# A hybrid attention, Fourier and conv-FFN encoder on one core: where a unit's turned probabilities are copied, when the last query tile is built, and how the value products are grouped

## Chip, cores, metric

The kernel runs on one core of a Trainium2 chip. The metric is the device time of one execution in microseconds. Two batches of 512 tokens with 1024 channels go through one encoder layer with shared weights.

## The reference, cut to what matters

```
def windowed_gqa(q, k, v, rel_table, sink):      # 8 heads of 64, 2 key heads, |q-k| <= 128
    for each block i of 128 queries, keys start-128 .. start+256:
        logits = q_blk @ k_blk.T * scale + bias          (masked outside the window)
        m      = maximum(max(logits), sink)
        p      = exp(logits - m)
        probs  = p / (sum(p) + exp(sink - m))
        out    = probs @ v_blk

x   = layer_norm(x)
h   = x @ w_in                                   # q | k | v | fourier columns
mix = concat(rms_norm(windowed_gqa(...)), rms_norm(fourier_mix(...))) @ w_o
x   = layer_norm(ALPHA * x + mix)
x   = layer_norm(ALPHA * x + conv_ffn(x))        # 1024 -> 2 x 2816 -> 1024
```

## The kernel before

Almost every product is made of three TensorE matmuls over a high part and a low part of each operand (helper `mm3`, L792 to L794). ScalarE writes the high parts, VectorE the low ones. The program is one hand-written instruction stream for each engine, and the streams meet only through semaphores. What an engine executes next is what stands next in its own stream. The order of the streams is thus the schedule.

The change lies in the attention stage. Its work is cut into 16 **units**, n = 0 to 15. A unit is one block of 128 queries of one batch and one key head, so four query heads, j = 0 to 3. Units 2e and 2e+1 are **pair** e, the two key heads of one block. The blocks come in the order of `PAIRS`: (0,0), (1,0), (0,1), (1,1), (2,0), (2,1), (3,0), (3,1) as (block, batch). Blocks 0 and 3 see two key blocks (logits 256 wide), blocks 1 and 2 see three (384 wide). Units 0, 1, 4, 5, 12, 13, 14, 15 thus have two key blocks, the others three.

A unit goes through these steps:

- TensorE `scores(n, j)` (L998, L999): the logits of head j go into one of three PSUM banks, by turns. Score number s = 4n+j waits until `logits` number s-3 has been read.
- VectorE `logits(n, j)` (L1510): adds the bias, keeps the row's extreme, writes `prob`, frees the bank.
- ScalarE `exp(n, j)` (L2098), in place, with row sums.
- GpSimd `normalise(n)` (L710, L713): reciprocal of the sums, four scalings of `prob`.
- TensorE `turn_probs(n, i)` (L1021): four transposes of key block i into PSUM bank 3+i, which must have been emptied of unit n-1.
- The copy to `pT`: VectorE `probs_out(n, 0)` and `probs_out(n, 1)` (L1518), ScalarE `probs_third(n)` for the third block.
- TensorE `weigh_pair(e, blocks)` (L1042): probabilities times values, for both units of pair e. Each of its fp32 matmuls has two records in the trace, so a key block of a pair has four records.
- ScalarE `attn_high(e)` and VectorE `attn_low(e)` (L1298, tile `mal`) split the result; ScalarE also squares it and GpSimd sums the squares (`attn_squares`). The result of pair e goes to PSUM bank 6 + e % 2, so `weigh_pair(e)` waits for e-1 of these `attn_low`.

The three loops over n run two units ahead: iteration n holds `scores(n+2, 0..3)` on TensorE, `logits(n+2, 0..3)` on VectorE and `exp(n+2, 0..3)` on ScalarE, and between them the transposes and copies of unit n. In TensorE's iteration n the order is scores 0, scores 1, turn 0, scores 2, turn 1, scores 3, turn 2 (three blocks only), then the value products. In iterations 14 and 15 no scores are left; `out_four(0)` and `out_four(1)`, the first products with `w_o` (12 matmuls each), stand at their heads. They need `wo_low(0, k)` (L1529), which VectorE makes in the iterations behind those of `WO_UNITS`, n = 4, 5, 11 and 13.

Before the loop stand the projections of `w_in`. The last one, tile 11 (the last query tile, `project(11, 0)` and `project(11, 1)`, 12 matmuls each), is split: the first half stands ahead of the loop and the second half at the head of iteration 1. ScalarE's `proj_high(11)` stands at the head of iteration 1 and VectorE's `proj_low(11)` (L1354) in iteration 1 between `logits(3, 1)` and `logits(3, 2)`. The scores of unit 4 are the first to need it.

VectorE's iteration n reads, before the change: logits 0, logits 1, (n = 1: `proj_low(11)`), logits 2, logits 3, (odd n from 5 on: `attn_low((n-5)//2)`), (n = 4, 5, 11, 13: a `wo_low`), `probs_out(n, 0)`, `probs_out(n, 1)`; the `attn_low` and `wo_low` thus stand ahead of the copies. The value products of pair e stand at the end of two iterations: all its key blocks but the last at n = 2e+2, the last at n = 2e+3.

Of the kernel before, what the change touches and what calls it, by code (L numbers as in the profile page):

```python
# [36 lines left out]
UNITS = NSEQ * TB * KV  # L37
# [34 lines left out]
WO_UNITS = (3, 4, 10, 12)  # L72


def key_blocks(blk):
    return [kb for kb in (blk - 1, blk, blk + 1) if 0 <= kb < TB]
# [98 lines left out]
def build(nc, x_prompt, x_sample, ln_in_g, ln_in_b, rel_table, w_in, attn_sink, w_fourier, g_attn,  # L175
# [171 lines left out]
    with ExitStack() as ctx:  # L347
# [441 lines left out]
        def _(pe):  # L789
# [75 lines left out]
            def project(j, h):  # L865
                b, i = divmod(j, TILES)
                bank = 4 + j % 2
                if h == 0:
                    if j >= 2:
                        if (j - 2) % TILES == VTILE:  # L870
                            pe.wait_ge(vst_ready, (j - 2) // TILES + 1)
                            if j > TILES:
                                pe.wait_ge(vz_out, 2)
                        else:
                            pe.wait_ge(qk_lo, qk_count(j - 2))
                pe.wait_ge(st_lo_done, 2 * j + h + 1)
                for k in range(4 * h, 4 * h + 4):
                    last = mm3(ps[:, bank, :], st_hi[:, j % 2, k, :], st_lo[:, j % 2, k, :], xh[b][:, k, :], xl[b][:, k, :],
                               k == 0, k == KT - 1)
                if h:  # L880
                    last.then_inc(proj_ps, 1)
# [89 lines left out]
            def four_square_sums():  # L971
                pe.wait_ge(sqf_done, 6)
                pe.wait_ge(four_out, 3 * 7)
                pe.wait_ge(const_set, 3)
                for t in range(TT):
                    q = t % TB * P
                    last = pe.matmul(ps[:, 6, t:t + 1], sqN[:, t // TB, q:q + P], ones[:], start=True, stop=True)
                last.then_inc(ss_ps, 1)
# [42 lines left out]
                    last = pe.transpose(ps[:, 3 + i, j * P:(j + 1) * P], prob[:, n % 3, j, 1 + i * P:1 + (i + 1) * P], ident[:])  # L1021
                last.then_inc(pt_ps, 1)

            def weigh_pair(e, blocks):


                blk, b = PAIRS[e]
                kbs = key_blocks(blk)
                if e == 0:
                    pe.wait_ge(vz_out, 2)  # L1030
                    pe.wait_ge(var_mix, 1)
                elif e == 1:
                    pe.wait_ge(mf_lo, 8)
                    pe.wait_ge(sq_done, 8)
                elif blocks[0] == 0:
                    pe.wait_ge(o_sq, e - 1)
                    pe.wait_ge(o_lo, e - 1)
                for i in blocks:
                    turned(2 * e + 1, i)
                    for kv in range(KV):  # L1040
                        n, rows = 2 * e + kv, slice(kv * HD, (kv + 1) * HD)
                        last = pe.matmul(ps[rows, 6 + e % 2, :], vz[b][:, kbs[i], rows], pT[n % 4 // 2][:, n % 2, i, :],  # L1042
                                         start=i == 0, stop=i == len(kbs) - 1)
                if blocks[-1] == len(kbs) - 1:
                    last.then_inc(pv_done, 1)

            def out_four(g):
                t, h = GROUPS[g]
# [72 lines left out]
            scores(1, 3)  # L1121
            project(11, 0)
            four_square_sums()

            for n in range(UNITS):
                if n == 1:
                    project(11, 1)
                if n >= UNITS - 2:
                    out_four(n - UNITS + 2)
                for j in range(GRP):  # L1130
                    if n + 2 < UNITS:
                        scores(n + 2, j)
                    if 1 <= j <= len(key_blocks(unit(n)[0])):
                        turn_probs(n, j - 1)
                if n >= 2:
                    blocks = range(len(key_blocks(PAIRS[n // 2 - 1][0])))
                    weigh_pair(n // 2 - 1, blocks[-1:] if n % 2 else blocks[:-1])
            weigh_pair(UNITS // 2 - 1, range(2))
            out_four(2)
            out_attn(0)  # L1140
            attn_square_sums()
# [152 lines left out]
        def _(dve):  # L1294
# [49 lines left out]
            def proj_low(j):  # L1344
                b, i = divmod(j, TILES)
                dve.wait_ge(qk_hi, qk_count(j))
                if i == KTILE:
                    for kv in range(KV):
                        rows = slice(kv * HD, (kv + 1) * HD)
                        lo_part(kl[b][rows, kv, :], ps[rows, 4 + j % 2, :], kh[b][rows, kv, :], qk_lo)  # L1350
                else:
                    for kv in range(KV):
                        own, rows = slice(kv * HD, (kv + 1) * HD), slice((1 - kv) * HD, (2 - kv) * HD)
                        last = dve.scalar_tensor_tensor(out=qs[b][kv][rows, i - 2, :], in0=ps[own, 4 + j % 2, :], scalar=QK_SCALE,  # L1354
                                                        in1=f32(qs[b][kv][own, i - 2, :]), op0=ALU.mult, op1=ALU.subtract)
                    last.then_inc(qk_lo, 1)
# [157 lines left out]
            def probs_out(n, i):  # L1514
                dve.wait_ge(pt_ps, pt_before(n) + i + 1)
                if n >= 4:
                    dve.wait_ge(pv_done, (n - 4) // 2 + 1)
                dve.tensor_scalar(pT[n % 4 // 2][:, n % 2, i, :], ps[:, 3 + i, :], 1.0, None, ALU.mult).then_inc(pt_out, 1)  # L1518

            def attn_low(e):  # L1520
                blk, b = PAIRS[e]
                dve.wait_ge(o_sq, e + 1)
                cols = slice(blk * P, (blk + 1) * P)
                lo_part(mal[b][:, :, cols], ps[:, 6 + e % 2, :].rearrange("p (j q) -> p j q", j=GRP), mah[b][:, :, cols], o_lo)

            def wo_low(p, k):
                dve.wait_ge(wo_hi, 4 * p + k + 1)
                gain = V_GMIX + (4 if p % 2 == 0 else 0) + k
                dve.scalar_tensor_tensor(out=wol[p][:, k, :], in0=wor[p][:, k, :], scalar=vec[:, gain:gain + 1], in1=f32(woh[p][:, k, :]),  # L1529
                                         op0=ALU.mult, op1=ALU.subtract).then_inc(wo_lo, 1)  # L1530
# [17 lines left out]
            for n in range(UNITS):  # L1548
                for j in range(GRP):
                    if n + 2 < UNITS and j < 2:  # L1550
                        logits(n + 2, j)
                    if n == 1 and j == 1:
                        proj_low(11)
                    if n + 2 < UNITS and j == 1:
                        logits(n + 2, 2)
                        logits(n + 2, 3)
                    if j == 1 and n >= 5 and n % 2:
                        attn_low((n - 5) // 2)
                    if j == 1 and n - 1 in WO_UNITS:
                        wo_low(0, WO_UNITS.index(n - 1))  # L1560
                    if 1 <= j <= 2:
                        probs_out(n, j - 1)
                if n == UNITS - 1:
                    for k in range(4):
                        wo_low(1, k)
                    attn_low(UNITS // 2 - 2)
# [342 lines left out]
        def _(act):  # L1909
# [39 lines left out]
            def proj_high(j):  # L1949
                b, i = divmod(j, TILES)  # L1950
                act.wait_ge(proj_ps, j + 1)
                if j == 10:
                    act.wait_ge(mf_lo, 8)
                src = ps[:, 4 + j % 2, :]
                if i == KTILE:
                    for kv in range(KV):
                        rows = slice(kv * HD, (kv + 1) * HD)
                        copy(kh[b][rows, kv, :], ps[rows, 4 + j % 2, :], qk_hi)
                elif i == VTILE:
                    copy(vst[:], src, vst_ready)  # L1960
                else:
                    copy(qs[b][0][0:HD, i - 2, :], ps[0:HD, 4 + j % 2, :], None, QK_SCALE)
                    copy(qs[b][1][HD:P, i - 2, :], ps[HD:P, 4 + j % 2, :], qk_hi, QK_SCALE)
# [164 lines left out]
            exp(1, 2)  # L2128
            exp(1, 3)
            for n in range(UNITS):  # L2130
                if n == 1:
                    proj_high(11)
                for j in range(GRP):
                    if n + 2 < UNITS:
                        exp(n + 2, j)
                    if j == 2 and len(key_blocks(unit(n)[0])) == 3:
                        probs_third(n)
                if n >= 4 and n % 2 == 0:
                    attn_high(n // 2 - 2)
                if n in WO_UNITS:  # L2140
                    wo_high(0, WO_UNITS.index(n))
                elif n == UNITS - 1:
                    for k in range(4):
                        wo_high(1, k)
                    attn_high(UNITS // 2 - 2)
# [246 lines left out]
```

## Time and profile before

| | us |
|---|---|
| median of 3 runs | 962.49 |
| lowest, highest | 962.41, 963.23 |
| the profiled execution, its own time | 963.37 |
| span of that execution in the trace | 961.6 |
| TensorE busy in the span | 944.0 (98%) |
| VectorE busy | 786.2 (82%) |
| ScalarE busy | 471.7 (49%) |
| GpSimd busy | 282.2 (29%) |

All times in the text are from the span's start. The profiled execution took 0.88 us longer than the median, and 1.77 us of it lie outside the span. The attention loop takes the stretch from 152.9 to 221.9 us. Matmul records overlap, since a matmul's duration reaches to its modelled end: what a run of matmuls costs is read from the start of the first to the start of what stands next on the engine.

### The profile page before, as it was taken

What the parts mean: (1) busy time and instruction counts of PE and PEld (TensorE: products, weight loads), DVE (VectorE), ACT (ScalarE), POOL (GpSimd) and SP (SyncE); (2) the same over time, 40 slices, a digit from 0 to 9 for tenths busy, and PEclk for the clock granted to TensorE, in tenths of its full rate; (3) what the DMA queues carried; (4) which work ended last, traced back from release to release, by engine and by line L of the source; (5) the groups of instructions that cost most, each with busy time, mean ns of one, the idle gap of its engine ahead of it and who ended that gap; (6) DMA issues with size and microseconds to landing.
All of it is one profiled execution on the core that took longest, in us unless ns stands there. A gap on an engine that the chain in (4) does not pass through costs nothing.

```text
span 961.6 us, 12084 instructions
## 1 busy us (share of the span) xinstructions
PE 944.0 (98%) x4402; PEld 773.6 (80%) x4402; DVE 786.2 (82%) x1147; ACT 471.7 (49%) x706; POOL 282.2 (29%) x257
## 2 busy tenths in 40 slices
PE   7999999999999999999999999999999999999996
PEld 6888887667888788888888888888888888888885
DVE  5666488987886899889798888898888699977798
ACT  5575467868014664554455445445545754333200
POOL 2300327993940000010010001100000199990032
PEclk9999999999999999999999999999999999999999
DMA  8245153928031136365555464654527886564212
GB/s 312 83 87 175 22 132 136 304 45 305 10 144 43 67 91 160 79 164 132 121 142 134 100 172 100 142 148 105 153 66 262 339 340 232 190 229 171 96 66 109
DMA packets 110811, 142.06 MB, mean 148 GB/s; under 512 B 21164, under 2 KB 72320, under 8 KB 110753
## 3 DMA queue, kind: packets, MB, share of 16 engines
q1 hardware_dynamic: 104352, 129.69, 40.6%
q0 software_dynamic: 5184, 9.44, 7.2%
q10 hardware_dynamic: 1216, 2.17, 0.7%
q8 instruction: 35, 0.57, 0.2%
q14 instruction: 24, 0.19, 0.1%
HBM read 112.18 MB, written 47.97 MB: 167 GB/s over the span
## 4 chain that ended last, share of the span: by engine, by line
PE 93%; DVE 4%; issue 2%; DMA 1%; ACT 0%; POOL 0%; SPq 0%; DVEq 0%
PE ps L792 28%; PE ps L794 28%; PE ps L793 28%; PE ps L1042 2%; PE ps L1021 2%; DVE bn L1301 1%; DVE acc L1862 1%; PE ps L998 1%; PE ps L1154 1%; PE ps L999 1%; DMA acc<-in_x_prompt 1%; PE ps L827 1%; DVE pT L1518 0%; DVE prob L1510 0%; DVE mv L1305 0%
## 5 line engine op out<-in xcount | busy, mean ns | idle before, releaser
L792 PE MATMUL ps<-db_hi,ga_hi 128*128 128x512 f32 x252 | 98.0, 389 | 0.0
L793 PE MATMUL ps<-db_lo,ga_hi 128*128 128x512 f32 x252 | 98.0, 389 | 0.0
L794 PE MATMUL ps<-db_hi,ga_lo 128*128 128x512 f32 x252 | 98.0, 389 | 0.0
L792 PE MATMUL ps<-x1h,wa_hi 128*128 128x512 f32 x192 | 75.6, 394 | 0.0
L794 PE MATMUL ps<-x1h,w_lo 128*128 128x512 f32 x192 | 74.8, 389 | 0.0
L2220 ACT ACTIVATE hc<-U,taps 128x512 f32<-128x512 f32 x60 | 48.7, 813 | 53.1 <-DVE U L1697 41.5
L793 PE MATMUL ps<-x1l,wa_hi 128*128 128x512 f32 x192 | 74.7, 389 | 0.0
L737 POOL TENSOR_TENSOR acc<-acc,gain_bc 128x1024 f32<-128x1024 f32 x12 | 40.5, 3374 | 84.6 <-ACT bias_bc L1912 84.6
L2225 ACT ACTIVATE hc<-hc 128x512 f32<-128x512 f32 x44 | 27.9, 633 | 71.3 <-DVE hc L1714 71.3
L1912 ACT ACTIVATE ga_hi<-ga_raw 128x1536 fp32r<-128x1536 f32 x21 | 31.3, 1490 | 62.0 <-DMA db_raw<-in_w_down 28.8
L1298 DVE TENSOR_TENSOR ga_lo<-ga_raw,ga_hi 128x1536 fp32r<-128x1536 f32 x21 | 48.5, 2310 | 9.9 <-ACT ga_hi L1912 9.9
L793 PEld LDWEIGHTS ps<-db_lo,ga_hi 128*128 128x128 f32 x252 | 47.3, 188 | 9.9
L794 PEld LDWEIGHTS ps<-db_hi,ga_lo 128*128 128x128 f32 x252 | 47.3, 188 | 9.8
L792 PEld LDWEIGHTS ps<-db_hi,ga_hi 128*128 128x128 f32 x252 | 47.3, 188 | 9.8
L1298 DVE TENSOR_TENSOR w_lo<-w_raw,wa_hi 128x512 fp32r<-128x512 f32 (+1 forms) x64 | 54.9, 884 | 0.0
L1912 ACT ACTIVATE wa_hi<-w_raw 128x1024 fp32r<-128x1024 f32 x44 | 46.4, 1062 | 15.8 <-DVE w_raw L1615 15.4
L764 POOL DMA_DIRECT2D ts_scratch<-ts_scratch x9 | 7.3, 812 | 154.6 <-DVE gated L1724 154.6
L760 POOL DMA_DIRECT2D ts_scratch<-in_w_down x9 | 7.6, 842 | 143.8 <-DVE gated L1726 143.8
L1912 ACT ACTIVATE U<-ps 128x512 f32<-128x512 f32 x60 | 35.6, 594 | 25.2 <-PE ps L794 25.1
L1710 DVE SCALAR_TENSOR_TENSOR hc<-U,taps,hc 128x511 f32<-128x511 f32 x60 | 43.2, 748 | 5.5 <-ACT hc L2220 5.5
L1714 DVE SCALAR_TENSOR_TENSOR hc<-U,taps,hc 128x511 f32<-128x511 f32 x60 | 43.3, 749 | 1.4
L794 PEld LDWEIGHTS ps<-x1h,w_lo 128*128 128x128 f32 x192 | 36.0, 188 | 7.5
(314 smaller groups left out, 2892.5 us busy)
## 6 DMA issues: line engine op xcount, KB each, us to landing
w_raw<-in_w_up SPq DMA_DIRECT2D x44, 512.0 KB, 4.9
ga_raw<-gs_scratch SPq DMA_DIRECT2D x21, 768.0 KB, 4.6
ts_scratch<-in_w_down SPq DMA_DIRECT2D x12, 768.0 KB, 14.9
gs_scratch<-gsum SPq DMA_DIRECT2D x9, 1024.0 KB, 4.5
db_raw<-ts_scratch SPq DMA_DIRECT2D x12, 768.0 KB, 6.2
db_raw<-in_w_down SPq DMA_DIRECT2D x9, 768.0 KB, 6.5
ts_scratch<-in_w_down POOLq DMA_DIRECT2D x18, 256.0 KB, 5.1
gs_scratch<-gated SPq DMA_DIRECT2D x9, 512.0 KB
```

The source lines that it names most:

```text
L737: chain.mark(pool.tensor_tensor(dst, dst, gain_bc[:], ALU.mult))
L792: pe.matmul(out, whi, xhi, start=start, stop=False, skip_group_check=onto)
L793: pe.matmul(out, whi, xlo, start=False, stop=False, skip_group_check=onto)
L794: return pe.matmul(out, wlo, xhi, start=False, stop=stop, skip_group_check=onto)
L1021: last = pe.transpose(ps[:, 3 + i, j * P:(j + 1) * P], prob[:, n % 3, j, 1 + i * P:1 + (i + 1) * P], ident[:])
L1042: last = pe.matmul(ps[rows, 6 + e % 2, :], vz[b][:, kbs[i], rows], pT[n % 4 // 2][:, n % 2, i, :], start=i == 0, stop=i == len(kbs) - 1)
L1298: dve.tensor_tensor(out, full, f32(hi), ALU.subtract).then_inc(done, 1)
L1710: chain.mark(dve.scalar_tensor_tensor(out=hc[:, part, b, 1:SEQ], in0=src[:, 0:SEQ - 1], scalar=tap(v, part, 0), in1=hc[:, part, b, 1:SEQ], ...
L1714: dve.scalar_tensor_tensor(out=hc[:, part, b, 0:SEQ - 1], in0=src[:, 1:SEQ], scalar=tap(v, part, 1), in1=hc[:, part, b, 0:SEQ - 1], op0=AL ...
L1912: ins = act.activation(out, in_, ACT.Copy, scale=scale) if scale != 1.0 else act.activation(out, in_, ACT.Copy)
L2220: act.activation(hc[:, part, b, :], src, ACT.Identity, bias=taps[:, 1, col + 2 * FT:col + 2 * FT + 1], scale=taps[:, 0, col + 2 * FT:col + ...
L2225: act.activation(hc[:, 0, b, :], hc[:, 0, b, :], ACT.Gelu).then_inc(gelu_done, 1)
```

## The change

Three things are moved. No instruction is added or removed.

- VectorE: the two copies `probs_out(n, 0)` and `probs_out(n, 1)` stand directly behind the four logits of the iteration. `attn_low` and `wo_low` come after them.
- The last query tile: `project(11, 1)` stands ahead of the loop; `proj_low(11)` and `proj_high(11)` stand at the end of iteration 0, behind `logits(2, 3)` and the copies of unit 0, and behind `exp(2, 3)`.
- TensorE: `weigh_pair(e)` does all key blocks of the pair in one run at the end of iteration n = 2e+2. Odd iterations have none; the last pair follows the loop as before.

```
-            def weigh_pair(e, blocks):
+            def weigh_pair(e):
...
-                elif blocks[0] == 0:
+                else:
                     pe.wait_ge(o_sq, e - 1)
                     pe.wait_ge(o_lo, e - 1)
-                for i in blocks:
+                for i in range(len(kbs)):
                     turned(2 * e + 1, i)
...
-                if blocks[-1] == len(kbs) - 1:
-                    last.then_inc(pv_done, 1)
+                last.then_inc(pv_done, 1)
...
             four_square_sums()
+            project(11, 1)
             for n in range(UNITS):
-                if n == 1:
-                    project(11, 1)
...
-                if n >= 2:
-                    blocks = range(len(key_blocks(PAIRS[n // 2 - 1][0])))
-                    weigh_pair(n // 2 - 1, blocks[-1:] if n % 2 else blocks[:-1])
-            weigh_pair(UNITS // 2 - 1, range(2))
+                if n >= 2 and n % 2 == 0:
+                    weigh_pair(n // 2 - 1)
+            weigh_pair(UNITS // 2 - 1)
...                                              (VectorE)
-                    if n == 1 and j == 1:
-                        proj_low(11)
                     if n + 2 < UNITS and j == 1:
                         logits(n + 2, 2)
                         logits(n + 2, 3)
-                    if j == 1 and n >= 5 and n % 2:
-                        attn_low((n - 5) // 2)
-                    if j == 1 and n - 1 in WO_UNITS:
-                        wo_low(0, WO_UNITS.index(n - 1))
                     if 1 <= j <= 2:
                         probs_out(n, j - 1)
+                if n == 0:
+                    proj_low(11)
+                if n >= 5 and n % 2:
+                    attn_low((n - 5) // 2)
+                if n - 1 in WO_UNITS:
+                    wo_low(0, WO_UNITS.index(n - 1))
...                                              (ScalarE)
-                if n == 1:
-                    proj_high(11)
                 for j in range(GRP):
                     if n + 2 < UNITS:
                         exp(n + 2, j)
                     if j == 2 and len(key_blocks(unit(n)[0])) == 3:
                         probs_third(n)
+                if n == 0:
+                    proj_high(11)
```

## Rows read from the trace of the kernel before

**Rows 1.** Windows: length, busy by engine (instructions), granted clock, DMA share, GB/s

```profile
150.00:210.00 60.00, 57.02 (x353) 40.67 (x353) 52.39 (x153) 45.37 (x136) 55.11 (x96) 1.00 0.53 176
300.00:915.00 615.00, 615.00 (x2733) 507.92 (x2732) 527.66 (x654) 303.00 (x363) 130.31 (x70) 1.00 0.52 155
955.00:961.60 6.60, 0.00 (x0) 0.00 (x0) 3.94 (x8) 0.00 (x0) 0.99 (x1) 0.71 0.41 159
```

**Rows 2.** Waits of TensorE, 150 to 222 us: total, times, longest

```profile
PE ps L1021 <- DVE pT L1518: 2.0, 3, 0.8
```

**Rows 3.** Timeline of TensorE, around iteration 3: start, duration, instruction, [idle before]

```profile
166.11 0.38 PE L998 MATMUL ps<-kh,q 128*128 128x256 f32 x1
...
168.18 0.60 PE L1021 MATMUL ps<-ident,prob 128*128 128x128 f32 x4
168.70 1.08 PE L1042 MATMUL ps<-pT,vz 128*64 128x512 f32 x4
169.71 0.44 PE L998 MATMUL ps<-kh,q 128*128 128x384 f32 x1
```

**Rows 4.** Timeline of VectorE, then of TensorE: iterations 5 and 6

```profile
177.81 0.74 DVE L1529 SCALAR_TENSOR_TENSOR wol0F<-wor0F,vec,woh0F 128x512 fp32r<-128x512 f32 x1
178.47 1.28 DVE L1518 TENSOR_SCALAR pT<-ps 128x512 f32<-128x512 f32 x2
...
179.30 0.63 PE L1021 MATMUL ps<-ident,prob 128*128 128x128 f32 x4 [0.76 <-DVE pT L1518]
```

**Rows 5.** Timelines of ScalarE, VectorE and TensorE: iterations 0 to 2

```profile
156.14 0.62 ACT L2098 ACTIVATE prob<-prob,negm 128x385 f32<-128x385 f32 x1
...
158.21 1.20 ACT L1912 ACTIVATE q<-ps 64x512 fp32r<-64x512 f32 x2 [1.36 <-PE ps L794]
...
155.48 0.62 DVE L1510 CUSTOM_DVE_ANT_0 prob<-ps,bias,nsink 128x384 f32<-128x384 f32 x1 [0.16 <-PE ps L999]
...
159.86 1.39 DVE L1354 SCALAR_TENSOR_TENSOR q<-ps,q 64x512 fp32r<-64x512 f32 x2
161.28 0.62 DVE L1510 CUSTOM_DVE_ANT_0 prob<-ps,bias,nsink 128x384 f32<-128x384 f32 x1
...
158.01 0.33 PE L998 MATMUL ps<-kh,q 128*128 128x384 f32 x1
...
161.96 0.39 PE L998 MATMUL ps<-kh,q 128*128 128x256 f32 x1 [0.15 <-DVE negm L1510]
```

**Rows 6.** Timeline of TensorE: iteration 9 and the last scores of iteration 10

```profile
191.15 0.44 PE L998 MATMUL ps<-kh,q 128*128 128x384 f32 x1
...
193.10 0.42 PE L998 MATMUL ps<-kh,q 128*128 128x384 f32 x1
...
193.53 0.60 PE L1021 MATMUL ps<-ident,prob 128*128 128x128 f32 x4
...
196.76 0.36 PE L998 MATMUL ps<-kh,q 128*128 128x256 f32 x1
```

**Rows 7.** Timeline of VectorE: the end of iteration 9 and the start of iteration 10

```profile
194.28 0.69 DVE L1298 TENSOR_TENSOR mal<-ps,mah 128x512 fp32r<-128x512 f32 x1
...
196.08 0.47 DVE L1510 CUSTOM_DVE_ANT_0 prob<-ps,bias,nsink 128x256 f32<-128x256 f32 x1
```

**Rows 8.** Timelines of TensorE, then VectorE: iteration 13 to behind the last pair

```profile
207.52 0.39 PE L998 MATMUL ps<-kh,q 128*128 128x256 f32 x1
...
215.37 0.50 PE L792 MATMUL ps<-woh0F,mfh 128*128 128x512 f32 x1
...
218.24 1.04 PE L1021 MATMUL ps<-ident,prob 128*128 128x128 f32 x8
219.20 2.79 PE L1042 MATMUL ps<-pT,vz 128*64 128x512 f32 x12
...
221.93 0.50 PE L792 MATMUL ps<-woh0F,mfh 128*128 128x512 f32 x1
...
218.87 1.29 DVE L1518 TENSOR_SCALAR pT<-ps 128x512 f32<-128x512 f32 x2 [1.58 <-PE ps L1021]
```

## The prediction

> **What bounds the kernel now.** I read the windows first. From 300 to 915 us TensorE is busy in all 615 us [rows 1], so whatever the attention stage gains or loses ahead of it arrives undiminished at the end. In the stage itself, 150 to 210 us, TensorE is busy 57.02 of 60 us, GpSimd 55.11 and VectorE 52.39 [rows 1]: three engines close to their limits. The waits say who makes TensorE idle there: mostly copies to pT that come late, 2.0 us in three waits [rows 2]. The timelines say why: the copy stands behind `wo_low` and `attn_low` at 178.47, and the transposes start at 179.30, after 0.76 us of idleness [rows 4]. So a copy placed earlier is a sound idea for that wait. The question is what then comes late.
>
> **The prices.** TensorE: a value run of four records takes 168.70 to 169.71, 1.01 us [rows 3]; one of twelve takes 219.20 to 221.93, 2.73 us [rows 8]. Four further records thus cost 0.86, and one of eight 1.87. A value run behind transposes starts 0.52 after them [rows 3]. The last scores (384 wide) to the transposes behind them: 193.10 to 193.53, 0.43 [rows 6]; for 256 wide I estimate 0.32, narrower by the ratio of the streamed columns in the 0.18 us of one matmul. VectorE: attn_low and two copies take 194.28 to 196.08, so 1.80, each 0.60 [rows 7]. A `wo_low` takes 177.81 to 178.47, 0.66 [rows 4]. Releases: the logits that start at 161.28 let TensorE go at 161.96, 0.68 later [rows 5] (0.55 for 256 wide, an estimate: that operation is 0.13 shorter). A copy that starts at 178.47 lets it go at 179.30, 0.83 later [rows 4].
>
> **Part 1, grouping the value products.** Seven odd iterations (3 to 15) had a run of their own; that of iteration 15 ran into the last pair's. Six runs go. A run behind transposes costs a start 0.52 instead of 0.35 behind them, and 1.01 instead of 0.86: 0.32, with the slower first scores behind it about 0.34. TensorE's own work falls by 6 x 0.34 = 2.0 us. The work moves, though: an even iteration now ends with up to 2.73 us of value products (before: 1.87), an odd one with none.
>
> **Part 2, the cycle that this creates.** VectorE can only begin the logits of an odd iteration when TensorE leaves the even iteration's value run. In iteration 9 the first scores start at 191.15, and the four logits end at 194.28, 3.13 later [rows 6, 7]. Then come two copies and attn_low, 1.80, in the old or the new order. Only then come the logits of the next iteration, at 196.08 [rows 7], and scores 3 of that even iteration must wait for the first of them, since three banks are all there are. With 0.55 for the release that is 196.63, and scores 3 start at 196.76 [rows 6]. **The kernel before is exactly balanced here, with 0.1 us to spare.** That this balance held was due to the 0.86 to 1.01 us of value products in the odd iteration, which kept TensorE busy meanwhile. After the change TensorE arrives about 1 us earlier at scores 3, waits, and then has a longer value run ahead of the scores that VectorE needs. The copies' new place does nothing for it: the sum ahead of the next logits is the same.
>
> So from the start of an odd iteration's scores to the next such start:
> - iterations 7 to 9: 3.13 + 1.80 + 0.68 + 0.43 + 0.52 + 2.73 = 9.3.
> - 5 to 7, with a `wo_low` and pair 2 of two blocks: 3.13 + 1.80 + 0.66 + 0.68 + 0.43 + 0.52 + 1.87 = 9.1.
> - 9 to 11, iteration 10 being 256 wide: 3.13 + 1.80 + 0.55 + 0.32 + 0.52 + 2.73 = 9.05.
> - 11 to 13, all 256 wide (logits end after 3.13 - 4 x 0.14 = 2.57), a `wo_low`, no third block (0.35 from scores 3 to the run): 2.57 + 1.80 + 0.66 + 0.55 + 0.35 + 2.73 = 8.65.
> - 3 to 5 has no attn_low yet. There the copies end after 2.57 + 1.20, logits and release 0.68 make 4.45; TensorE gets to scores 3 at about the same time by its own work, and 0.55 + 2.73 follow: 7.75.
>
> These sum to 43.85. Before, iteration 3 started at 166.11 and iteration 13 at 207.52, 41.41 [rows 3, 8]. **The loop costs +2.45.** In this sum the removed waits and the 0.34 a run are already in.
>
> **Part 3, the last query tile.** TensorE does the same work up to 158.0 in either order, so iteration 1 starts at 158.0 in both [rows 5]. But VectorE now gets the scores of unit 2 behind the projection: its logits(2, 3) start not at 155.48 [rows 5] but about half a us after the last scores of iteration 0, at 158.1. The copies of unit 0 start at 158.65 and 159.25, and the first transposes of iteration 1, due at 158.7, wait until 159.5 (+0.83). ScalarE's exp follows the logits by 0.66 and takes 0.62 (155.48, 156.14 [rows 5]), so proj_high starts at 159.4 and is done after 1.20 [rows 5]. VectorE starts proj_low at 160.6, idle for 0.75 before it, and logits(3, 0) 1.42 later (159.86 to 161.28 [rows 5]), at 162.05. Scores (3, 3) wait for that until 162.73. Then VectorE has four logits of 0.54 and a copy ahead of TensorE: logits(3, 3) end at 164.2, the transposes of unit 2 start at 165.0, and two scores, two more transposes and a value run of eight records bring iteration 3 to 168.8. Before: 166.11 [rows 3]. **+2.7**, of which 0.86 is the value block that came along from iteration 3. GpSimd's normalise is not late here: unit 2 has its exp by 159.4. For this part the bounds are +1.7 (if the wait for proj_low costs only what is beyond the old waits of iteration 1) and +3.2.
>
> **Part 4, the end.** From iteration 13 on: scores 3 leave at 1.6, the VectorE logits end after 2.57, and the two copies, attn_low and wo_low(0, 3) after 5.0; released at 5.15. out_four(0) reaches its fourth quarter at 1.95 + 2.15 = 4.1, so a wait of 1.05. Before, the value run of iteration 13 and a `wo_low` ahead of the copies covered it. out_four(0) ends at 5.85, eight transposes take 0.96 (218.24 to 219.20), the eight records of pair 6 take 1.87, out_four(1) 2.87 (215.37 to 218.24) [rows 8]: 11.55. Then the transposes of unit 15. VectorE's copy follows 0.63 behind their start (218.24, 218.87 [rows 8]), and two copies. And `weigh_pair(7)` waits for six attn_low: attn_low(5), which stood ahead of these copies, now stands behind them. 11.55 + 0.63 + 1.20 + 0.83 = 14.2, where the transposes alone would end at 12.5. With 1.87 the end is at 16.05; before it was 221.93 - 207.52 = 14.41 [rows 8]. Before, the last block of pair 6 covered the copy's wait. **+1.65.** Everything else that is moved (SyncE's load of `w_o` and its weight copies, which start 2.4 us earlier once tile 11 is projected) has no one waiting for it in this stage.
>
> **Sum.** 2.7 + 2.45 + 1.65 = 6.8 us. The profiled execution would go from 963.37 to 970.2, its span from 961.6 to 968.4. It took 0.88 longer than the median, so the median goes from 962.49 to **969.3**.
>
> **The rivals.**
> *Only TensorE's own work counts.* Then the runs give 2.0 and the three waits for copies 2.0: 962.5 - 4.0 = 958.5, faster. For it speaks that TensorE is busy 95% of the stage [rows 1]. It decides if VectorE reaches the logits of an even iteration before TensorE gets to scores 3, that is, if the cycle has about 1 us of slack; the rows give it 0.1 [rows 6, 7]. Chance 0.07.
> *The loop absorbs it, only the ends lose.* If GpSimd, at 92% [rows 1], and not VectorE sets the pace of the loop before, the lengthened VectorE cycle could use its slack and the loop would take what it took: 962.5 + 2.7 + 1.65 = 966.8. Against it: no wait of TensorE in the stage is put down to GpSimd, while VectorE's copies hold it three times [rows 2]. Chance 0.1.
> *Gains and losses cancel.* The start costs its lower bound, the end only the copy's 0.5, and the loop gains the removed runs: 962.5 + 1.7 + 0.5 - 2.0 = 962.7, no difference. Chance 0.06.
> *The clock falls.* TensorE now waits 0.85 and 2.1 us within 5 us in iteration 1 and about 1 us in each even iteration. The granted clock is 1.00 throughout the stage with its waits up to 0.85, and falls (0.71 on average) only in the last 6.6 us, where TensorE has no work at all [rows 1]. If it fell to its lower level of 1.2 GHz in iteration 2, the 4.5 us of TensorE work there would take twice as long: 969.3 + 4.5 = 973.8. Chance 0.04. The Trainium skill, TensorE: Matmul & The Clock Gate, section "A second HAM failure mode: psum-queue depth-cycling", speaks against the change here: it tells of a kernel cycling through PSUM banks whose short idle moments between groups of matmuls made the clock swing. This trace has such moments and a steady clock; by that rule the result would be this rival's.
>
> **How the numbers follow.** The forecast has 0.73, with its own range 967 to 971 (the bounds of part 3, and 0.2 for each of the five periods). Slower by over 0.2% (about what a measurement of this kernel can tell from no change) hold the forecast, the absorbed loop and the clock: 0.87. Within 0.2%: 0.06. Faster: 0.07. The range goes from 965.5 to 971.5, taking in the absorbed loop.
>
> **What the profile will show.** TensorE waits for `negm` (logits) before scores 3 of iterations 6, 8, 10 and 12, 0.5 to 1.2 us each, and for about 2 us in iteration 1. The waits for pT in the even iterations do not vanish (0.4 to 0.8 each), since logits end late. A wait of 1 us for `wol0F` inside out_four(0), and of 1.1 to 1.6 for `mal` before the last pair. Value runs of 8 and 12 records only. The odd iterations' scores start 9.1 to 9.3 apart. Wrong I am if VectorE idles as long before the logits of even iterations as now, or if no wait for `negm` shows.

## The result and the profile after

The changed kernel takes 971.63 us (median of 5 runs, 971.21 to 972.07) against 962.49 for the kernel before (also 5 runs here, 961.58 to 963.23): ratio 1.0094, 95% interval 1.008 to 1.0108. It is slower by 9.1 us. The forecast was 969.3 with a range of 965.5 to 971.5. The sign was right, the size too small by 2.3 us, and the measured time lies 0.13 us above the range. The profiled execution took 971.33 us with a span of 969.5.

TensorE's waits in the stage (150 to 235 us; total, times, longest), beside [rows 2]:

```profile
PE ps L998 <- DVE negm L1507: 4.1, 5, 1.9
PE ps L1021 <- DVE pT L1515: 3.1, 6, 0.7
PE ps L1042 <- DVE mal L1295: 1.6, 1, 1.6
PE ps L792 <- DVE wol0F L1526: 1.0, 1, 1.0
```

The waits for logits (`negm`) that hardly existed are now the largest, and two new ones stand at the end. The waits for copies did not vanish, they doubled in number. TensorE's timeline in iterations 1 to 3 (start, duration, instruction, idle before), beside [rows 3, 5]:

```profile
150.03 1.84 PE L977 MATMUL ps<-ones,sqN 128*128 128x1 f32 x16
...
158.45 0.62 PE L1021 MATMUL ps<-ident,prob 128*128 128x128 f32 x4 [0.70 <-DVE pT L1515]
...
161.80 0.69 PE L998 MATMUL ps<-kh,q 128*128 128x384 f32 x1 [1.93 <-DVE negm L1507]
...
164.22 1.09 PE L1021 MATMUL ps<-ident,prob 128*128 128x128 f32 x4 [0.55 <-DVE pT L1515]
164.96 0.56 PE L998 MATMUL ps<-kh,q 128*128 128x256 f32 x1
...
167.80 2.07 PE L1042 MATMUL ps<-pT,vz 128*64 128x512 f32 x8
169.80 0.39 PE L998 MATMUL ps<-kh,q 128*128 128x256 f32 x1
```

The 1.93 us are the wait for logits(3, 0) behind `proj_low(11)`. What follows is the surprise: four transposes now take 0.74 us to the next instruction (164.22 to 164.96), where the same four behind a wait took 0.38 before:

```profile
163.20 0.63 PE L1021 MATMUL ps<-ident,prob 128*128 128x128 f32 x4 [0.73 <-DVE pT L1518]
163.58 0.36 PE L998 MATMUL ps<-kh,q 128*128 128x256 f32 x1
```

The windows (length, busy of PE, PEld, DVE, ACT and POOL, granted clock, DMA share, GB/s), beside [rows 1], say why:

```profile
158.00:163.30 5.30, 2.92 (x16) 2.58 (x16) 4.43 (x11) 3.15 (x9) 4.68 (x7) 0.81 1.05 391
163.30:168.80 5.50, 4.95 (x22) 3.79 (x23) 4.36 (x14) 3.58 (x12) 3.82 (x7) 0.56 1.05 330
168.80:225.00 56.20, 51.07 (x305) 34.62 (x301) 42.16 (x121) 38.88 (x116) 46.09 (x81) 1.00 0.47 143
```

The granted clock falls to its lower level, 1.2 GHz, in the wait and comes back at about 168. After that it is 1.00 through the rest of the stage, with all its other waits, the 1.59 us before the last pair (226.5 to 228.1) among them.

To compare the stages I count from the start of the square sums (L977; 151.20 us before, 150.03 after), and then from the end of one even iteration's value run to the end of the next, that is, to where scores or `out_four` start behind the run:

| stretch | before | forecast | after | difference |
|---|---|---|---|---|
| square sums to iteration 3 | 14.91 | +2.7 | 19.77 | +4.86 |
| iteration 3 to 5 | 7.96 | 7.75 | 7.80 | -0.16 |
| 5 to 7 | 8.37 | 9.1 | 9.12 | +0.75 |
| 7 to 9 | 8.71 | 9.3 | 9.33 | +0.62 |
| 9 to 11 | 8.33 | 9.05 | 9.06 | +0.73 |
| 11 to 13 | 8.04 | 8.65 | 8.71 | +0.67 |
| 13 to behind the last pair | 14.41 | +1.65 | 16.13 | +1.72 |
| sum | 70.73 | +6.8 | 79.92 | +9.19 |

The sum, 9.19, is as large as the difference of the medians, 9.14. The two profiled executions differ by less, 7.96 us (963.37 and 971.33), because the one of before reached the square sums 1.17 us later (151.20 against 150.03), with nothing changed ahead of them. Behind the stage both take the same, 739.7 and 739.6 us, so nothing is given back. The loop and the end came out within 0.1 us of the forecast in each stretch. The start did not.

Two of the waits are smaller than forecast: scores 3 of iterations 8 and 10 wait 0.23 and 0.20 us for logits, where 0.5 to 1.2 were expected. In these iterations the wait for a copy ahead of them takes 0.28 and 0.50; the period, which adds up the whole chain, holds all the same.

The loop's mechanism in TensorE's timeline, the last scores of iterations 6, 8, 10 and 12, beside [rows 6]:

```profile
183.87 0.44 PE L998 MATMUL ps<-kh,q 128*128 128x384 f32 x1 [0.89 <-DVE negm L1507]
...
192.34 0.44 PE L998 MATMUL ps<-kh,q 128*128 128x384 f32 x1 [0.23 <-DVE negm L1507]
193.32 2.79 PE L1042 MATMUL ps<-pT,vz 128*64 128x512 f32 x12
196.05 0.44 PE L998 MATMUL ps<-kh,q 128*128 128x384 f32 x1
...
201.51 0.39 PE L998 MATMUL ps<-kh,q 128*128 128x256 f32 x1 [0.20 <-DVE negm L1507]
...
210.66 0.39 PE L998 MATMUL ps<-kh,q 128*128 128x256 f32 x1 [0.86 <-DVE negm L1507]
```

and of VectorE around iteration 9, beside [rows 7]:

```profile
196.81 0.62 DVE L1507 CUSTOM_DVE_ANT_0 prob<-ps,bias,nsink 128x384 f32<-128x384 f32 x1 [1.71 <-PE ps L999]
...
199.18 1.28 DVE L1515 TENSOR_SCALAR pT<-ps 128x512 f32<-128x512 f32 x2
200.38 0.68 DVE L1295 TENSOR_TENSOR mal<-ps,mah 128x512 fp32r<-128x512 f32 x1
200.97 0.48 DVE L1507 CUSTOM_DVE_ANT_0 prob<-ps,bias,nsink 128x256 f32<-128x256 f32 x1
```

The logits of iteration 10 start 4.92 us after the scores at 196.05, as they started 4.93 after them before (191.15 to 196.08 [rows 6, 7]). The order of copies and attn_low changed and the sum did not. Meanwhile VectorE idles 1.71 us in front of the odd iteration, during TensorE's value run: the two engines take turns.

The end, TensorE, beside [rows 8]:

```profile
218.96 0.49 PE L792 MATMUL ps<-woh0F,mfh 128*128 128x512 f32 x1 [0.96 <-DVE wol0F L1526]
...
228.08 1.94 PE L1042 MATMUL ps<-pT,vz 128*64 128x512 f32 x8 [1.59 <-DVE mal L1295]
```

### The profile page after: what moved, and what is told of

Read it like the earlier page. It is cut to its first block, busy times and chain, and to the rows that moved or that the text cites. A ratio compares the mean times of both kernels' runs of the same rounds, so it can differ in the third digit from the quotient of the medians.

```text
span 969.5 us, 12082 instructions
## 1 busy us (share of the span) xinstructions
PE 944.6 (97%) x4402; PEld 774.4 (80%) x4402; DVE 785.5 (81%) x1147; ACT 471.4 (49%) x706; POOL 280.7 (29%) x257
## 4 chain that ended last, share of the span: by engine, by line
PE 91%; DVE 5%; issue 2%; DMA 1%; ACT 0%; POOL 0%; SPq 0%; DVEq 0%
PE ps L792 28%; PE ps L793 28%; PE ps L794 28%; PE ps L1042 2%; DVE bn L1298 1%; PE ps L1021 1%; DVE acc L1859 1%; PE ps L998 1%; PE ps L1151 1%; PE ps L999 1%; DVE pT L1515 1%; DMA acc<-in_x_prompt 1%; PE ps L827 1%; DVE prob L1507 0%; DVE mal L1295 0%
## 5 line engine op out<-in xcount | busy, mean ns | idle before, releaser
L2095 ACT ACTIVATE prob<-prob,negm 128x257 f32<-128x257 f32 (+1 forms) x64 | 35.4, 555 | 19.8 <-DVE negm L1507 19.6
```

The source lines that it names most:

```text
L2095: act.activation(prob[:, n % 3, j, 0:1 + width], prob[:, n % 3, j, 0:1 + width], ACT.Exp, bias=negm[:, n % 3, j:j + 1], scale=-1.0, accum_ ...
```

## The experiments

Each experiment has a short name, which stands in brackets. The kernel before was measured again beside each group of runs, with medians of 963.09, 962.34 and 962.72 us; a difference of medians between two groups is thus sure to about half a us only. The stretches of a profiled execution repeat much better, to 0.05 us where the order and the clock are the same.

**Is it the clock?** (fill20) Dummy transposes, which write a PSUM bank that nobody reads then, fill the long wait.

```
                 for j in range(GRP):
+                    if n == 1 and j == 3:
+                        for _ in range(20):
+                            pe.transpose(ps[:, 7, 0:P], ident[:], ident[:])
                     if n + 2 < UNITS:
                         scores(n + 2, j)
```

> The changed kernel with 20 dummy transposes of the identity added to TensorE's queue in iteration 1, just ahead of the last scores, where it waited 1.93 us for logits. Theory of the clock: that wait makes the granted clock fall to 0.56 in the 5.5 us behind it, which costs 2.2 us; with the wait filled the clock stays at 1.00 and the kernel takes 969.4, faster although TensorE has more to do. Rival, the forecast's sum was too small for another reason (the weight copies of SyncE, which load the DMA engines in the same stretch, or a longer chain through ScalarE): no change, 971.6, or slightly slower. The start of iteration 3, 19.8 us after the square sums in the changed kernel, comes at 17.6 by the theory.

969.45 us (968.87 to 969.86), ratio to the kernel before 1.0069 (1.0054 to 1.0084). With more work for TensorE the kernel is 2.2 us faster than the changed one (2.8 if each is compared with the kernel before beside it). The windows of this run:

```profile
158.00:163.30 5.30, 4.84 (x36) 4.13 (x36) 4.46 (x12) 3.17 (x9) 5.07 (x7) 1.00 1.04 381
163.30:168.80 5.50, 5.22 (x36) 3.70 (x37) 4.35 (x15) 3.42 (x12) 4.76 (x8) 1.00 1.04 327
```

The clock is 1.00, while the DMA load (1.04, 381 and 327 GB/s) is that of the changed kernel. So the weight copies were not the cause. Its timeline:

```profile
149.50 1.84 PE L977 MATMUL ps<-ones,sqN 128*128 128x1 f32 x16
...
163.58 0.63 PE L1021 MATMUL ps<-ident,prob 128*128 128x128 f32 x4 [0.73 <-DVE pT L1518]
163.96 0.36 PE L998 MATMUL ps<-kh,q 128*128 128x256 f32 x1
...
167.35 0.39 PE L998 MATMUL ps<-kh,q 128*128 128x256 f32 x1
```

The start takes 17.85 us (149.50 to 167.35): +2.94 against before, where the forecast had +2.7. The other 1.92 of the +4.86 are the clock, in the profiled executions. Run by run this is not shown: of the five runs of the changed kernel two have a granted clock of 0.997 over the whole run, as the filled ones have, and they took 971.21 and 971.63, no less than the three at 0.993 to 0.995.

The same with 8 transposes instead of 20 (fill8):

> As with 20 dummy transposes, but only 8 of them, 0.7 us of the 1.93 us wait. If it is the length of one uninterrupted wait that makes the clock fall, a wait of 1.2 us is no longer than others in the loop at which the clock stays, and the kernel takes 969.4. If it falls all the same, 971.6, and the two neighbouring waits of iteration 1 count together.

969.46 us (969.18 to 971.31; three of the four runs within 0.6 us, the fourth as slow as the changed kernel), ratio 1.0076 (1.0061 to 1.0091). In its profiled execution a wait of 1.06 us is left at that place and the clock is 1.00:

```profile
161.70 0.44 PE L998 MATMUL ps<-kh,q 128*128 128x384 f32 x1 [1.06 <-DVE negm L1510]
```

The start takes 17.85 us here too. Whether the length of the one wait or its neighbours with it make the clock fall is not settled by this run; group_only, below, has a longer wait at which it stays.

**The three terms, one edit undone or done alone.**

The last query tile back in its old places, the other two edits kept (old_tile; the lines with `project(11, 1)`, `proj_low(11)` and `proj_high(11)` of the change undone):

> The changed kernel with the last query tile back in its old places (second half of the projection, high and low parts in iteration 1); grouping and copies as changed. Theory of the three terms: the start costs only the value block that moved into iteration 2 (0.9), the loop 2.6 and the end 1.7: 967.7, clock 1.00 throughout. Rival, the start is expensive because copies or grouping are late there, not because of the tile: above 970.

967.60 us (967.49 to 968.87). The stage takes 75.89 us by the same count, +5.16. The start is 15.77, so +0.86, the value block alone. The tile's move costs 4.0 us of the 9.1: 2.08 of waiting (17.85 - 15.77) and the 1.92 of the clock.

The tile alone moved in the kernel before (tile_only):

> The kernel before with the last query tile alone moved. Theory: 1.9 us of waiting in iteration 1 and 2.2 us of the lower clock behind it, nothing later: 966.5, with a wait for logits of about 2 us and a granted clock near 0.5 in the 5 us behind it. Rival, the clock falls only together with the other two edits: 964.4. Rival, the head start of the tile pays: below 962.5.

965.74 us (964.60 to 966.26), ratio 1.0033 (1.002 to 1.0045): +2.7 to the kernel before beside it (963.09), less than the 3.4 to 4.0 expected. The wait is there, and the clock falls:

```profile
161.66 0.58 PE L998 MATMUL ps<-kh,q 128*128 128x384 f32 x1 [1.93 <-DVE negm L1509]
...
163.97 1.09 PE L1021 MATMUL ps<-ident,prob 128*128 128x128 f32 x4 [0.45 <-DVE pT L1517]
```

```profile
158.00:163.30 5.30, 3.06 (x16) 2.55 (x16) 4.46 (x13) 3.15 (x9) 4.82 (x7) 0.86 1.04 389
163.30:168.80 5.50, 5.05 (x33) 3.88 (x32) 4.78 (x15) 3.77 (x14) 4.69 (x8) 0.83 1.07 317
```

It comes back earlier than in the changed kernel (0.83 against 0.56 in the second window). The start takes 17.59 us, +2.68, and the loss is all there: 2.08 by waiting, as above, leaves 0.6 for the clock. The term for the wait holds, that for the clock was too large here.

The value products alone grouped (group_only; in the kernel before, `weigh_pair` as in the change):

> The kernel before with the value products grouped alone. Theory of the VectorE cycle: the order of copies and attn_low does not matter for the time from the odd iteration's scores to the next even logits, so the loop loses its 2.6 to 3.0 us here too; the start loses 0.9, the end gains 0.6 (attn_low and wo_low stand ahead of the copies as before): 965.6, clock 1.00. Rival, TensorE's work counts and grouping saves six starts of a run: 960.5.

966.83 us (965.85 to 968.04), 3.7 above the kernel before beside it; expected 3.1. From iteration 3 on the waits are all for copies now, since these stand behind attn_low and wo_low, and the longest stands in iteration 6:

```profile
PE ps L1021 <- DVE pT L1516: 6.3, 5, 2.0
...
180.05 0.63 PE L1021 MATMUL ps<-ident,prob 128*128 128x128 f32 x4 [1.96 <-DVE pT L1516]
```

Behind this wait of 1.96 us the clock stays at 1.00 (178 to 184 us), though it is longer than the 1.93 us behind which it fell in the changed kernel. Iterations 3 to 13 take 44.47 us, +3.06 against before, and with the copies moved as well (old_tile) 43.99. So grouping costs the loop its time whatever the order of the copies. The rival, 960.5 by TensorE's own work, is out. Here too the clock fell, unexpectedly, behind waits that are the same as in the kernel before:

```profile
159.77 0.38 PE L998 MATMUL ps<-kh,q 128*128 128x256 f32 x1 [0.85 <-DVE q L1352]
160.43 0.39 PE L998 MATMUL ps<-kh,q 128*128 128x256 f32 x1 [0.16 <-DVE negm L1508]
161.66 1.03 PE L1021 MATMUL ps<-ident,prob 128*128 128x128 f32 x4 [0.73 <-DVE pT L1516]
```

The start takes 17.38 us, where old_tile with the same tile and the same grouping has 15.77 at a clock of 1.00. These 1.61 us at the lower clock account for the kernel's being above the expectation.

The copies alone moved ahead (copies_only):

> The kernel before with the copies alone moved ahead of attn_low and wo_low. Theory: the waits for copies in iterations 6 and 12 turn into waits for logits of about the same length, and the end loses 0.8 because the last pair waits for attn_low(5), now behind the copies: 963.1, no measurable difference. Rival, the removed waits count: 960.5.

963.18 us (962.23 to 964.23), ratio 1.0008 (0.9998 to 1.0017), no difference that can be told. The wait for a copy in iteration 6 has become one for logits, 0.57 us where it was 0.76 [rows 4], and the last value run starts 0.58 us late (the trace names no releaser for it; attn_low, which it must wait for, starts at 219.82 and the run at 220.60):

```profile
180.38 0.44 PE L998 MATMUL ps<-kh,q 128*128 128x384 f32 x1 [0.57 <-DVE negm L1510]
```

**The end.** (tail) In the changed kernel, attn_low and wo_low ahead of the copies in iterations 13 and 15 alone:

```
+                    if early and j == 1:          # early: n in (13, 15)
+                        attn_low((n - 5) // 2)
+                        if n == 13:
+                            wo_low(0, 3)
                     if 1 <= j <= 2:
                         probs_out(n, j - 1)
...
-                if n >= 5 and n % 2:
+                if n >= 5 and n % 2 and not early:
                     attn_low((n - 5) // 2)
-                if n - 1 in WO_UNITS:
+                if n - 1 in WO_UNITS and not early:
                     wo_low(0, WO_UNITS.index(n - 1))
```

> The changed kernel with attn_low and wo_low ahead of the copies in iterations 13 and 15 alone. Theory of the end: the wait for the last part of w_o in out_four(0), 0.96 us, and that for attn_low(5) ahead of the last pair, down to the copy's own wait of 0.5, go: 969.6. Rival, other engines are as late there: 971.6.

969.39 us (968.79 to 969.66), 2.2 us faster than the changed kernel. The waits for `wol0F` and `mal` are gone, and one of 0.4 us for a copy is left. The stretch from iteration 13 to behind the last pair takes 13.80 us instead of 16.13, as short as in group_only (13.79), where the copies were never moved. VectorE's order at the end was the cause of the loss, not the grouping by itself and not another engine.

**The cycle.** (shift) The changed kernel with the split of a pair's result an iteration earlier, so that attn_low falls where VectorE idles:

```
-                if n >= 5 and n % 2:                       (VectorE)
-                    attn_low((n - 5) // 2)
+                if n >= 4 and n % 2 == 0:
+                    attn_low(n // 2 - 2)
...
-                if n >= 4 and n % 2 == 0:                  (ScalarE)
-                    attn_high(n // 2 - 2)
+                if n >= 3 and n % 2 and n < UNITS - 1:
+                    attn_high((n - 3) // 2)
...
-                if s >= 5 and s % 2:                       (GpSimd)
-                    attn_squares((s - 5) // 2)
+                if s >= 4 and s % 2 == 0:
+                    attn_squares((s - 4) // 2)
```

> The changed kernel with the split of a pair's result made an iteration earlier (attn_high at the end of odd iterations, attn_low at the end of even ones, where VectorE idles 1.2 to 1.9 us, squares accordingly). Theory: this takes 0.6 us out of VectorE's chain between the odd scores and the even logits in each of four periods and up to 1.8 us out of the end: 967.4, periods of 8.5, 8.7, 8.5 and 8.05 us. Rival, GpSimd (86% busy) or TensorE holds the pace: periods as in the changed kernel, 9.1, 9.3, 9.1 and 8.7, and 970 or more, since only the end gains.

967.85 us (967.06 to 969.57). The periods are 8.74, 8.81, 8.61 and 8.15 us against 9.12, 9.33, 9.06 and 8.71, so 0.38 to 0.56 shorter, and the end takes 14.41 (16.13). Taking 0.6 us out of VectorE's chain shortens the period: the chain sets it. The trace also says why it is not the full 0.6. In iteration 6 the wait for logits is still there (0.50), and the chain is longer by a `wo_low` that took 0.88 us (182.61 to 183.49) instead of 0.66. In iterations 8 and 10 no wait for logits is left, so that TensorE's own work and its wait ahead of the first transposes set the pace. Some of these waits are put down to GpSimd now, in iterations 6 and 8:

```profile
PE ps L1021 <- POOL prob L713: 1.0, 2, 0.7
```

They are no longer (0.70 and 0.27) than the waits for a copy at the same places in the changed kernel (0.71 and 0.28), so that GpSimd costs anything here is not shown.

**Is there a version that beats both?** (group_shift) The tile in its old place and `WO_UNITS = (3, 5, 9, 11)` in addition:

> Grouped value products and early copies, with the tile in its old place, the split of a pair's result an iteration earlier, and the four wo_low in even iterations (4, 6, 10, 12), where VectorE idles. Theory of VectorE's cycle: nothing but logits and copies is left between the odd scores and the even logits, so the periods are 7.75, 7.85, 8.7, 8.45 and 7.4 us, 40.15 against 41.4 before; with 0.9 at the start and 0.6 gained at the end 961.4. Rival, GpSimd, which needs 8.4 us for two units of three blocks and already held TensorE for 1.0 us in the run with the split earlier, becomes the pace: 962.5 or more.

962.85 us (962.18 to 964.03), ratio 1.0000 (0.9991 to 1.0009): the rival's time. GpSimd now holds TensorE longest, 1.22 us of it in iteration 8, and the period from iteration 7 to 9 takes 9.83 us (182.77 to 192.60) where 8.7 were expected:

```profile
PE ps L1021 <- POOL prob L713: 1.9, 2, 1.2
PE ps L1021 <- DVE pT L1516: 1.6, 3, 0.7
```

The same without the grouping (nogroup_shift):

> The same without the grouping: value products in two runs as in the kernel before. Theory: the waits in iterations 6 and 12 (1.25 us in all) go, nothing takes their place: 961.2. Rival, GpSimd is as late as VectorE was: 962.3.

962.06 us (961.07 to 963.25), ratio 0.9991 (0.9982 to 1.0). The wait in iteration 6 shrank from 0.76 to 0.16; that in iteration 12 stayed as long, 0.52 for 0.49, and is for GpSimd now. The stage takes 70.34 us against 70.73, and so it does in nogroup_shift_fill below: 0.4 us less in each trace, which the medians can't confirm.

The kernel before with 8 dummy transposes ahead of scores (4, 0) and 7 ahead of the first transposes of unit 2 (before_fill):

> The kernel before with 8 and 7 dummy transposes in the two waits of iteration 2 (0.85 and 0.73 us). The clock fell to about 0.5 for some 4 us behind these waits in two kernels whose start is that of the kernel before, and not in the profiled run of the kernel before. Theory: it falls in some executions of the kernel before too, so filling the waits makes the median 0.5 to 1 us faster and the runs agree better. Rival, the clock has no part in the kernel before: no change.

962.33 us (961.88 to 963.33), ratio 0.9991 (0.9982 to 1.0). The expected 0.5 to 1 us is not shown by the medians, nor is it excluded; the last section comes back to it. Both together (nogroup_shift_fill):

> The kernel without grouping, with the split earlier and the waits of iteration 2 filled: if both theories hold, their gains add: 960.3 to 960.8. Rivals as in the two runs beside it.

961.84 us (961.11 to 962.92), ratio again 0.9991 (0.9982 to 1.0). The gains do not add measurably. No version tried is clearly faster than the kernel before.

**The stretches side by side.** Counted as in the table above, in the profiled executions:

| kernel | start | iterations 3 to 13 | end | sum | clock in the start |
|---|---|---|---|---|---|
| before | 14.91 | 41.41 | 14.41 | 70.73 | 1.00 |
| copies_only | 16.41 | 40.89 | 15.29 | 72.59 | falls |
| group_only | 17.38 | 44.47 | 13.79 | 75.64 | falls |
| old_tile (copies and grouping) | 15.77 | 43.99 | 16.13 | 75.89 | 1.00 |
| tile_only | 17.59 | 41.26 | 14.42 | 73.27 | falls |
| changed | 19.77 | 44.02 | 16.13 | 79.92 | falls |
| fill20 | 17.85 | 44.01 | 16.16 | 78.02 | 1.00 |

The table shows what each edit does where. Moving the copies takes 0.5 us out of the loop with or without grouping, and puts 0.9 us into the end without grouping but 2.3 with it. Grouping costs 3.1 us in the loop and takes 0.6 out of the end. The loss at the end is thus one of the copies' place, made larger by the grouping.

## Why the prediction was right and wrong

- **The bound and the price of the grouping (parts 1 and 2): right.** Five periods were forecast at 7.75, 9.1, 9.3, 9.05 and 8.65 and measured 7.80, 9.12, 9.33, 9.06 and 8.71. The group_only and shift runs show the chain by itself. That the copies' place does nothing for it was nearly right: it is worth 0.1 us a period, 0.5 in all (copies_only and group_only), probably since a copy lets TensorE go 0.83 us after its start and logits 0.68 [rows 4, 5].
- **The end (part 4): right**, +1.72 for +1.65, with the waits for `wol0F` and `mal` at 0.96 and 1.59; tail takes both away and 2.3 us of the stretch with them.
- **The start (part 3): the waits right, the result wrong.** Wait for the copy: 0.70; for logits(3, 0): 1.93; VectorE's idling before proj_low: 0.79 for the forecast 0.75. Without the clock the start costs 2.94, forecast 2.7.
- **The step that failed is the clock: the sum left it at nothing, and the fourth rival, which has it, got 0.04 and no part of the range.** It fell, and cost 1.92 us of the 2.39 by which the stretches' sum (9.19) passed the forecast (6.8); the rest is 0.24 in the start, 0.16 in the loop and 0.07 at the end. Without it the kernel took 969.45 (fill20), 0.15 from the forecast. The argument against it, in the prediction's words, was that the clock "is 1.00 throughout the stage with its waits up to 0.85". But part 3 itself made a wait of about 2 us, for which the trace of before had no counterpart. And the argument took one execution for a property of the kernel: in the profiled executions of group_only and copies_only the clock fell behind these very waits of before. The unknown should have stood in the range; then the range would have held the time. The rule quoted there from the Trainium skill, TensorE: Matmul & The Clock Gate, section "A second HAM failure mode: psum-queue depth-cycling", was the better guide: it tells of one kernel in which short idle moments between groups of matmuls made the clock swing. The trace after agrees (0.56 from 163.3 to 168.8 us); the traces of before and old_tile, with short waits of their own and a clock of 1.00, show that it need not happen.
- **Its size was over-stated**, 4.5 us for 1.9 (stretches) or 2.2 (medians). The 4.5 doubled all of TensorE's work in iteration 2. In part of that stretch TensorE waits for VectorE anyway (0.55 us at 164.22), and the last value run, 167.80 to 169.80, already takes 2.00, nearly the 1.87 of the full clock.
- The rival that TensorE's own work alone counts is excluded by group_only. That GpSimd has the loop's pace is wrong for the changed kernel, where no wait of TensorE is put down to it, and true for one period (iteration 7 to 9) once attn_low and wo_low are out of VectorE's chain (group_shift).

## What to carry to other kernels

Before two runs of an engine are joined or moved, add up the chain through the other engines that starts at their end, here scores, four logits, two copies, attn_low, next logits, and compare it with the time between: a stage in which the engines are interleaved finely may be balanced to 0.1 us, and a longer run on one engine is idle time on the next. Reordering inside such a chain mostly moves a wait from one name to another (0.1 us a period here); taking work out of it helps, until the next engine (GpSimd here) is reached. And one execution with a clock of 1.00 does not show that a kernel keeps it. A change that adds waits on TensorE close together should carry a term for the lower clock behind them in its range: here 0.6 us (tile_only) to 2.9 (shift, whose start took 20.73 against 17.85 in fill20).

## What was not expected of the hardware

The granted clock falls behind much shorter waits than the trace of before suggested, and not every time. Behind 0.70 and 1.93 us of waiting it was at its lower level for 3.4 to 6.8 us in the profiled executions of the changed kernel, tile_only, shift and tail. Behind the kernel before's own waits, 0.85, 0.16 and 0.73 us within 3 us, it fell in those of group_only and copies_only, and stayed at 1.00 in those of the kernel before, old_tile, group_shift and nogroup_shift. For copies_only (length, busy, clock, DMA):

```profile
158.00:161.30 3.30, 2.13 (x12) 1.36 (x11) 3.22 (x9) 2.07 (x8) 2.76 (x4) 1.00 0.92 318
161.30:165.10 3.80, 3.23 (x16) 3.26 (x16) 2.71 (x9) 2.32 (x9) 3.00 (x5) 0.55 1.05 389
165.10:170.00 4.90, 4.90 (x31) 2.94 (x31) 4.17 (x14) 3.61 (x13) 3.48 (x8) 1.00 1.04 350
```

The waits of one kernel thus do not decide it alone, nor does the length of one: the clock stayed at 1.00 behind 1.96 us in group_only and 1.59 us in the changed kernel. What else does stays open.

It is part of why runs of one kernel differ. Each run has its granted clock averaged over the whole run, and 3.4 us at half the clock lower that average by 0.002. Of the 55 runs of the kernel before that were made beside the experiments, 17 have 0.996, with a median of 963.45 us and none below 963.06; the other 38 have 0.997 or 0.998 and a median of 962.35. With the waits of iteration 2 filled, none of 22 runs has 0.996 (before_fill, nogroup_shift_fill), against 13 of 44 of their unfilled counterparts beside them (11 of 33 of before, 2 of 11 of nogroup_shift). So, as far as averages can show it, the clock does fall in some executions of the kernel before, and filling the waits seems to prevent it. The gain is small since only a third of the runs had anything to gain: 1.1 us in a third of them is 0.4 us, an estimate.

The clock is not all of the spread. Seven of the 38 runs at the higher clock also took over 963.06 us, and the profiled executions reach the square sums, ahead of every edit, anywhere from 149.46 (nogroup_shift) to 151.24 us (group_shift). The kernel before's own profiled execution was such a one: slow (963.37) with a clock of 1.00, at 151.20.
